# Waiting for the last chunk but one before a weight chunk is issued, in the last 39 chunks of an encoder layer

### Which function is being tuned?

```
proj = x @ w_in                      # ch cb cc dq dk dv mq gl
merged = ga*(conv @ w_conv_out) + gb*(att @ w_diff_out) + gc*(o @ w_mem_out)
x = layer_norm(alpha*x + merged @ w_o)
f = square(relu(x @ w_mlp1)) @ w_mlp2      # up, down
x = layer_norm(alpha*x + f)
```

### Which lines change?

From chunk 60 (out2_0 1) on, SyncE issues chunk c only once chunk c - 2 has landed whole, in addition to the wait for the slot. The first piece of the last chunk but one waits in the same way; each piece k of the last chunk waits until piece k of the one before has landed. The waits are SyncE's alone; the transfers, their order, slots and sizes stay as they are.

```diff
+EVEN_FROM = 60
...
                 wait_slot(c)
+                if c >= EVEN_FROM and chunk not in ENDING:
+                    wait_loaded(sp, CHUNKS[c - 2])
                 if chunk in ENDING:
+                    if chunk == ENDING[0]:
+                        wait_loaded(sp, CHUNKS[c - 2])
                     for k in range(KH):
+                        if chunk == ENDING[1]:
+                            sp.wait_ge(end_ready[0][k], 16)
                         sp.dma_start(tile(raw[SLOT[c]], k), piece(c, k)).then_inc(end_ready[ENDING.index(chunk)][k], 16)
                     continue
                 sp.dma_start(raw[SLOT[c]][:], stream[c]).then_inc(raw_ready[SLOT[c]], 16)
```

### What did one profiled run look like?

The page is one execution under the profiler, slowest core; times in us unless marked ns, Lnnn a source line. Parts: engine busy times, 40 slices in busy tenths (PEclk is TensorE's granted clock), DMA queues, the critical chain, the costliest instruction groups (busy, mean ns, idle before and its releaser), DMA issues.

```text
span 333.5 us, 4690 instructions; the slowest of 8 cores (328.0 to 333.5 us)
## 1 busy us (share of the span) xinstructions
PE 302.1 (91%) x1940; PEld 171.8 (52%) x1940; DVE 107.8 (32%) x230; ACT 59.7 (18%) x129; POOL 7.4 (2%) x21
## 2 busy tenths in 40 slices
PE   5999999999999999999999999999789985665673
PEld 2444464545445557777767798655255432222331
DVE  0007996674956564112111123222130000000003
ACT  1200062361111343223211122220000000000000
POOL 0000200000000000000004000000000000000000
PEclk9699999999999999999999999999979999999999
DMA  7999999999999999999999999999999999999951
GB/s 172 313 330 342 303 339 309 346 321 339 332 340 335 333 341 333 338 300 343 341 332 338 323 345 333 327 331 322 346 321 338 326 339 342 317 335 329 334 177 37
DMA packets 16980, 105.42 MB, mean 316 GB/s; under 512 B 2176, under 2 KB 2440, under 8 KB 4800
## 3 DMA queue, kind: packets, MB, share of 16 engines
q1 hardware_dynamic: 16464, 104.50, 94.7%
q0 software_dynamic: 480, 0.60, 0.8%
q10 hardware_dynamic: 16, 0.02, 0.0%
HBM read 104.83 MB, written 0.28 MB: 315 GB/s over the span
## 4 chain that ended last, share of the span: by engine, by line
PE 75%; DMA 22%; DVE 1%; issue 0%; ACTq 0%; SPq 0%; DVEq 0%
PE acc L915 31%; DMA raw<-stream 21%; PE part L935 18%; PE part L1136 7%; PE part L915 6%; PE part L1172 2%; PE turn L1153 2%; DMA gate_rows<-gate_in 2%; PE turn L1101 1%; PE turn L1115 1%; PE turn L1108 1%; PE turn L1064 1%; PE turn L1125 1%; PE turn L1090 1%; PE turn L1070 1%
## 5 line engine op out<-in xcount | busy, mean ns | idle before, releaser
L915 PE MATMUL acc<-raw,consts_sb 128*64 128x256 f32 x512 | 59.6, 383 | 0.0
L935 PE MATMUL part<-raw,raw 128*128 128x512 f32 x128 | 58.9, 620 | 0.0
L915 PEld LDWEIGHTS acc<-raw,consts_sb 128*64 128x64 f32 x512 | 35.1, 137 | 24.1 <-issue 8.3
L935 PEld LDWEIGHTS part<-raw,raw 128*128 128x128 f32 x128 | 25.1, 199 | 32.6 <-issue 32.5
L915 PE MATMUL acc<-raw,x 128*64 128x256 f32 x256 | 31.3, 393 | 10.6 <-DMA raw<-stream 10.5
L915 PE MATMUL part<-raw,h 128*64 128x512 f32 (+1 forms) x144 | 30.5, 554 | 8.0 <-DMA raw<-stream 7.9
L915 PEld LDWEIGHTS acc<-raw,x 128*64 128x64 f32 x256 | 18.4, 141 | 24.5 <-DMA raw<-stream 15.0
L780 DVE TENSOR_SCALAR stage<-acc 128x256 f32<-128x256 f32 x8 | 3.4, 424 | 69.4 <-PE acc L915 69.4
L915 PEld LDWEIGHTS part<-raw,h 128*64 128x64 f32 x144 | 9.2, 136 | 23.7 <-DMA raw<-stream 13.0
L831 DVE SCALAR_TENSOR_TENSOR near_cc<-raw,consts_sb,near_cc 128x512 f32<-128x512 f32 x28 | 18.8, 743 | 0.0
L831 DVE SCALAR_TENSOR_TENSOR near_ch<-raw,consts_sb,near_ch 128x512 f32<-128x512 f32 x28 | 18.8, 739 | 0.0
(11 more groups left out here) (162 smaller groups left out, 300.8 us busy)
## 6 DMA issues: line engine op xcount, KB each, us to landing
raw<-stream SPq DMA_DIRECT2D x95, 1024.0 KB, 25.9
raw<-stream SPq DMA_DIRECT2D x16, 256.0 KB, 10.0
skew<-bias_rows POOLq DMA_DIRECT2D x4, 136.0 KB, 9.1
consts_sb<-consts SPq DMA_DIRECT2D x1, 341.0 KB, 10.8
out<-rows SPq DMA_DIRECT2D x2, 128.0 KB, 1.8
onehot_sb<-bias_table SPq DMA_DIRECT2D x1, 73.0 KB, 13.1
gate_rows<-gate_in ACTq DMA_DIRECT2D x4, 5.0 KB
sides<-gate_in POOLq DMA_DIRECT2D x4, 1.0 KB, 6.1
```

Source lines behind the costliest of these rows:

```text
L915: mm = pe.matmul(dst[a * T:(a + 1) * T], stationary[a], moving[a], start=start, stop=stop)
L935: mm = pe.matmul(part[f][:], w[:, cols], tile(raw[SLOT[CHUNK_NO["xT", half]]], k), start=half == 0 and k == 0, stop=half == 1 and k == KH - 1)
```

### How fast was the old version?

| | before |
|---|---|
| median of 3 timed runs | 335.42 us (332.86 to 335.59) |
| the profiled execution's own time | 335.42 us |
| span of its slowest core (core 4) | 333.5 us; all cores 328.0 to 333.5 |
| PE busy | 302.1 us, 91% |
| DVE, ACT, POOL busy | 107.8, 59.7, 7.4 us |
| DMA over the span | 105.42 MB, mean 316 GB/s |
| queue q1, which carries the stream | 94.7% of 16 engines' span |

### What was predicted before the run?

The prediction took the weight stream to bound the stretch changed. From 335.4 us it subtracted 5.2 us for the end and added 1.3 us for the shallow queue: 331.5 us, range 327.8 to 337.0.

### Faster or slower?

Slower: a run takes 4.8% more time than it did.

The kernel became slower: 350.65 us (median) against 334.2 us for the kernel before, measured again in the same rounds. The ratio is 1.048, 95% interval 1.0447 to 1.0513. It lies outside the range forecast.

A forecast was written before the change was run, and what follows sets the result against it.

The forecast's parts named there:

- the price of a queue of two chunks: Waits from chunk 60 on: one queued chunk nearly covers the next one's issue and start; 0.02 to 0.05 us each, 39 chunks.
- the gain at the end: End of the stream, core 4: engines kept within two chunks, only the last piece left after about 321.5 us; 5.2 us gained.
- what bounds the kernel: The stretch the change touches: bound by the weight stream, DMA engines busy 0.99 and 1.00 of the time, issuing not scarce.
- The start: After each wait, a new chunk's start takes at most 3.2 us and at least about 1.4 us, besides 0.55 us issue.
- the way to the slower side: At each wait, engines ahead run dry, laggards don't make it up: 0.2 us a chunk, 338 us; over 1% slower 0.23.

### Why was the prediction wrong?

The forecast was 331.5 us, a little faster; the kernel went from 334.2 to 350.65 us. The steps that failed are the price of a queue of two chunks, forecast at 1 to 2 us and measured at about 15, and the gain at the end, forecast at 5.2 us and measured at nothing.

**The main cause.** Waiting for the last chunk but one leaves two chunks, 2 MB, in flight at most, and two are too few. On core 4 the stream fell from 332 GB/s at a DMA share of 1.00 (the mean busy share of the 16 engines) to about 296 GB/s at 0.90 to 0.96, and a chunk took 3.55 us instead of 3.16 us. With three chunks in flight instead of two, nothing else changed, the kernel took 1.0016 times the time of the kernel before (0.9995 to 1.0038) and the share was 1.00 again; with one in flight it took 403.5 us against 328.5 us. That the depth decides is shown by these runs.

How the depth acts is an estimate that fits all three. With one in flight, a landing comes 4.9 us after its issue, of which 2.4 us are start and completion. The semaphore events of the trace give the landing of each of a chunk's 16 parts. With two in flight the first part landed a median 1.7 us before the last, and the mean part 1.1 us before it (core 4, 210 to 300 us; 1.3 to 1.7 and 0.9 to 1.1 us over all cores). The wait ends with the last part. The mean engine then has 3.2 - 1.1 = 2.1 us of work left and the one furthest ahead 3.2 - 1.7 = 1.5 us, both less than 2.4 us, so they run dry. With three in flight the engine furthest ahead was 2.6 us ahead (core 3) and had 6.3 - 2.6 = 3.7 us left, and none runs dry. By this estimate the mean engine idles for 0.3 us a chunk; the share of 0.93 gives 0.07 x 3.55 = 0.24 us. The other 0.15 us of the 0.39 us a chunk is slower work while busy, and its cause is open.

**Right: what bounds the kernel.** The weight stream bounds it to the end. The last piece was used 6.8 us before the end of core 4 before and after the change, and it came 13.0 us later, while the span grew by 13.1 us.

**Wrong: the price of the shallow queue.** The forecast held that one chunk of work "nearly covers" the start of the next and charged 0.02 to 0.05 us a chunk. It was about 0.39 us a chunk (3.55 - 3.16), 39 chunks of which are 15 us: a term of 1 to 2 us was mis-sized about tenfold. The start was not the missing number; its bounds, 1.4 to 3.2 us, held the 2.4 us that were then measured. The step that failed set that start against a full chunk of work, 3.2 us. It left out that the wait ends with the slowest of 16 parts, when the other 15 have already used up some of that work, and that the rate would not hold: 296 GB/s at a share of 0.93 is 318 GB/s for engines that are always busy, not 332. The mechanism was named as the way to the slower side and given 0.2 us a chunk, half its size.

**Wrong: the gain at the end.** The forecast saw 40 matmuls in one block behind a landing at 321.56 us, took the last three chunks to come together then, and expected 5.2 us from letting them come one after the other, with the last landing still at about 321.5 us. That was the mean engine's end. On core 4 of the kernel before, the pieces of the last chunk already came one after the other, 0.6 us apart, and TensorE's weight loads waited for each of the last three, until 326.73 us. At least one engine was still at work long after the mean one (windows of 1 us, share and GB/s last):

```profile
322.00:323.00 1.00, 1.00 (x8) 0.38 (x6) 0.00 (x0) 0.00 (x0) 0.00 (x0) 1.00 0.21 80
323.00:324.00 1.00, 1.00 (x12) 0.50 (x10) 0.00 (x0) 0.00 (x0) 0.00 (x0) 1.00 0.12 47
324.00:325.00 1.00, 1.00 (x12) 0.65 (x10) 0.00 (x0) 0.00 (x0) 0.00 (x0) 1.00 0.06 25
```

A share of 0.06 is one engine of 16, and alone it moves 25 GB/s, against 332 / 16 = 20.8 GB/s in the crowd. Every engine has its fixed sixteenth of every chunk. So stopping the others helps only as far as it speeds the laggard up, at most by a fifth while they stand still. That fits what evening the end alone brought: with waits on the last two chunks only, the kernel took 1.002 times the time of the kernel before (0.9997 to 1.0043), not 5 us less.

**Not the cause.** Waiting for all 16 parts as such is close to free: three chunks in flight, with as many waits, took 1.0016 times the time. The stop at chunk 60, where the engines idle until the laggard has caught up, costs little: with that one wait alone the ratio was 1.0043 (1.002 to 1.0065). Nor is it TensorE's clock. The granted clock was 0.83 in 270 to 300 us after the change and 1.00 before, but TensorE still waited for weights there, and with three chunks in flight it was 0.82 in 240 to 270 us (core 3) without a loss in the time.

**Open.** Whether what counts is the work left at the moment of the issue or the size of the window was not settled. Half chunks of 4 KB rows in the window of 2 MB took 346.8 us against 331.0 us (1.048), but with a window of four chunks they cost 1.025 by themselves. Nor is it shown why the engines are slower while busy. It is not the idling alone: with half chunks in the window of 2 MB they were busy for 0.96 to 0.99 of the time and moved 272 to 308 GB/s. The slow first 1.5 us of each chunk in the kernel with one in flight, at 66 to 164 GB/s, suggest that an engine that ran dry starts again slowly; this was not isolated.

### What carries over to other kernels?

Before a stream of transfers is throttled by waits on landings, compare what is left in the queue of the engine furthest ahead, not of the mean one, with the time from an issue to full rate. Here one more 1 MB chunk in flight made the difference between 4.8% and nothing. Before a gain is booked at the end of a stream, find the last landing itself: a block of matmuls that looks unbroken can hide waits, and here the weight loads showed them. A laggard that is seen at the end is worth fixing only if it would run much faster with the others stopped; ask first how much one engine alone can do.

### What did the runs show of the hardware?

- With nothing else queued, a 1 MB chunk issued by SyncE moved at only 66 to 164 GB/s from 0.5 until 2.0 us after the issue, then at 393 to 442 GB/s; it landed 4.9 us after the issue. The steady stream of the kernel before ran at 332 GB/s.
- One DMA engine alone moved 25 GB/s, and 20.8 GB/s when all 16 were at work.
- One engine could fall some 5 us behind the mean by the end of a 320 us stream: the mean engine was done at 321.1 us on core 4, and the last piece was used at 326.7 us. The Trainium skill, "DMA: Bandwidth & Descriptors", section on why a DMA increments its semaphore by 16, says that the engines finish independently and only the full count means that all has landed; the trace agrees.
- Transfers to 64 of the 128 partitions, in rows of 8 KB, kept all engines busy (share 1.01) and moved only 218 GB/s. Cutting 37 of the 99 chunks into two loads of 512 KB, with rows of 4 KB over all partitions, cost 2.5% of the kernel's time; whether by the size or the rows was not tested.
